# Down projection of a feed-forward layer: direct products against the seven-product form for six of eleven pairs of feature blocks

**Profile.** How to read it: one execution, slowest core, us unless ns; L and a number is a source line. 1 busy time by engine, 2 the same in 40 slices (tenths; PEclk the granted TensorE clock), 3 DMA queues, 4 the chain that set the end, 5 groups by cost and what they waited for, 6 DMA issues and landing times. The chain is left out here.

```text
span 2954.1 us, 60048 instructions
## 1 busy us (share of the span) xinstructions
PE 2784.7 (94%) x24793; PEld 2537.0 (86%) x24793; DVE 1754.9 (59%) x3047; ACT 1073.2 (36%) x2144; POOL 1203.6 (41%) x823
## 2 busy tenths in 40 slices
PE   5999999999998989999999998888989999999997
PEld 4887766666668989999999988878988999999996
DVE  4342245588874776666652278886486666664235
ACT  4511026622224643333321045765454333331012
POOL 2411137733315634444442134875544444443111
PEclk8999989999999999999999999999999999999999
DMA  8546400087753312232365233101332222346322
GB/s 300 204 159 219 142 20 4 32 286 272 275 186 96 120 52 104 101 106 94 113 234 182 75 114 109 43 27 53 89 104 82 101 106 93 114 147 239 126 100 91
DMA packets 232394, 377.86 MB, mean 128 GB/s; under 512 B 14522, under 2 KB 155195, under 8 KB 223668
## 3 DMA queue, kind: packets, MB, share of 16 engines
q1 hardware_dynamic: 200108, 253.95, 25.7%
q0 software_dynamic: 11776, 75.50, 7.1%
q10 hardware_dynamic: 20240, 44.57, 4.1%
HBM read 298.71 MB, written 73.28 MB: 126 GB/s over the span
## 5 line engine op out<-in xcount | busy, mean ns | idle before, releaser
L812 PE MATMUL ps<-HS,w_split 128*128 128x272 f32 x1920 | 272.5, 292 | 22.3 <-ACT sg L1080 10.1
L812 PEld LDWEIGHTS ps<-HS,w_split 128*128 128x128 f32 x1920 | 253.0, 190 | 28.2 <-ACT sg L1080 15.2
L828 PE MATMUL ps<-HS,w_ring 128*128 128x272 f32 x1920 | 272.9, 288 | 0.0
L828 PEld LDWEIGHTS ps<-HS,w_ring 128*128 128x128 f32 x1920 | 253.7, 189 | 0.0
L2392 PEld LDWEIGHTS ps<-HS_in,w_split 128*128 128x128 f32 x1728 | 223.3, 191 | 27.2 <-issue 16.4
L1806 DVE TENSOR_TENSOR Y<-Y,ps 128x272 f32<-128x272 f32 x256 | 112.1, 438 | 224.7 <-PE ps L828 224.7
L2392 PE MATMUL ps<-HS_in,w_split 128*128 128x272 f32 x1728 | 234.3, 294 | 8.5 <-DVE HS_in L2612 8.4
L1421 POOL TENSOR_TENSOR w_split<-w_raw,w_split 128x512 fp32r<-128x512 f32 x120 | 170.5, 1434 | 155.7 <-ACT w_split L1072 155.7
L783 PE MATMUL ps<-HS,w_ring 128*128 128x272 f32 x1296 | 170.9, 292 | 8.7 <-DVE HS L1730 3.8
L783 PEld LDWEIGHTS ps<-HS,w_ring 128*128 128x128 f32 x1296 | 166.5, 190 | 11.3 <-issue 8.4
L1421 POOL TENSOR_TENSOR w_ring<-w_raw,w_ring 128x512 fp32r<-128x512 f32 x40 | 61.6, 1540 | 269.8 <-ACT w_ring L1072 269.8
(11 more groups left out here) (521 smaller groups left out, 6366.2 us busy)
## 6 DMA issues: line engine op xcount, KB each, us to landing
hid_spill<-hid SPq DMA_DIRECT2D x40, 1088.0 KB, 7.3
w_mod_half<-w_mod_in SPq DMA_DIRECT2D x40, 1024.0 KB, 6.5
HS<-hid_spill ACTq DMA_DIRECT2D x32, 1088.0 KB, 10.4
w_raw<-w_ffn_gate_in SPq DMA_DIRECT2D x44, 512.0 KB, 3.9
w_raw<-w_ffn_up_in SPq DMA_DIRECT2D x44, 512.0 KB, 4.4
w_raw<-w_ffn_down_in SPq DMA_DIRECT2D x44, 512.0 KB, 4.3
x_part<-x_spill SPq DMA_DIRECT2D x54, 272.0 KB, 3.0
x_spill<-Y SPq DMA_DIRECT2D x12, 1088.0 KB, 5.6
```

Source lines behind the costliest of these rows:

```text
L812: ins = pe.matmul(psum(U.banks(u)[b]), part_slot(j, a)[:, k, :], token_part(n, j, e)[:, k, :], start=(j < 3 and k == 0 and i == 0), stop=( ...
L828: ins = pe.matmul(down_bank(n), slots[DOWN_SLOT[t]][:, a, d * P:(d + 1) * P], hid_cols(k, t, q)[:, e, :], start=(t == lo and j == 0), stop ...
```

**Starting point.**

| | before |
|---|---|
| median of 3 runs | 2953.28 us (2952.49 to 2963.64) |
| profiled execution's own time | 2956.03 us |
| its span | 2954.1 us |
| TensorE matmuls, busy | 2784.7 us, 94% |
| VectorE busy | 1754.9 us, 59% |
| GpSimd busy | 1203.6 us, 41% |
| ScalarE busy | 1073.2 us, 36% |
| mean granted clock | 0.978 |

**Computes.**

```python
D_MODEL = 1024
D_FF = ((8 * D_MODEL // 3 + 255) // 256) * 256      # 2816
...
def swiglu(h, wg, wu, wd):
    return (jax.nn.silu(h @ wg) * (h @ wu)) @ wd
...
        h = rmsnorm(x, p['norm_ffn_pre'][l]) * (1 + sc_f) + sh_f
        f = swiglu(h, p['w_ffn_gate'][l], p['w_ffn_up'][l], p['w_ffn_down'][l])
        x = x + g_f * rmsnorm(f, p['norm_ffn_post'][l])
```

**Change tried.** Of the eleven pairs of blocks, pairs 3 to 8 go to a seven-product form: two neighbouring pairs and one half of the tokens make a pass, six passes in all, each of seven products over four output blocks. The token parts of that form, differences of hidden values among them, are made one to three units behind the up products that gave them, split, and stored; seven row blocks are loaded per half and pass. The weights of these pairs are combined and split as seven parts. VectorE adds each product into Y, or into a shared buffer that is merged into Y at the end. The other ten blocks stay direct, in chunks of 2, 2 and 6. The core of the diff:

```diff
-CHUNKS = ((0, 2), (2, 4), (4, 8), (8, 12), (12, 16), (16, 22))
+CHUNKS = ((0, 2), (2, 4), (4, 10))
...
+PAIRS = tuple(range(3, NFG - 2))
+NPASS = len(PAIRS)
...
+        def product_bank(p, i, d):
+            return 4 * ((NPROD * p + i) % 2) + d
...
+            def load_pair(m):
+                for u in range(2):
+                    if m == 0:
+                        sp.wait_ge(down_lo, 3 + u)
+                    else:
+                        sp.wait_ge(part_lo, NPROD * (NBATCH + m))
+                    t = 2 * PAIRS[m] + u
+                    sp.dma_start(raw[u][:, :], wd_d[t * P:(t + 1) * P, :]).then_inc(part_in[u], 16)
+
+            def load_tokens(p, h):
+                k, n = p // 2, p % 2
+                if p < 2:
+                    sp.wait_ge(downs, 32 * p + 32)
+                else:
+                    sp.wait_ge(prod, S0 + 4 * NPROD * (p - 2) + (4 * NPROD if h else 16))
+                rows = slice(4, NPROD) if h else slice(0, 4)
+                for a in range(2):
+                    sp.dma_start(HS[:, a, rows, 2 * Q * n:2 * Q * n + 2 * Q].bitcast(F32),
+                                 part_spill[k, n][:, a, rows, :, :].rearrange("p r e q -> p r (e q)")
+                                 ).then_inc(tokens_in[n][h], 16)
...
+            sp.wait_ge(prod, S0)
             load_hid(sp, 1)
             store_hid(END - 1)
-            for t in range(4, NROWS):
+            load_pair(0)
+            load_pair(1)
+            sp.wait_ge(hid_out, 16 * U.stores(END))
+            sp.wait_ge(sum_out, 32 * NPASS * 2)
+            for h in range(2):
+                load_tokens(0, h)
+            load_pair(2)
+            for p in (1, 2):
+                for h in range(2):
+                    load_tokens(p, h)
+            for p in range(3, NPASS):
+                load_pair(p)
+                for h in range(2):
+                    load_tokens(p, h)
+            for t in range(CHUNKS[NCHUNK][0], NROWS - 1):
                 load_down(t)
+            load_last(sp, 0)
+            load_down(NROWS - 1)
+            load_last(sp, 1)
...
+            def halved(p, i):
+                f = NPROD * p + i
+                k, n = p // 2, p % 2
+                pe.wait_ge(part_lo, NPROD * (NBATCH + 2 * k + 1) + i + 1)
+                if i % 4 == 0:
+                    pe.wait_ge(tokens_in[n][i // 4], 32 * k + 32)
+                for d in range(KH):
+                    if f >= 2:
+                        if d % 2 == 0:
+                            pe.wait_ge(products_added, 2 * (f - 2) + d // 2 + 1)
+                    else:
+                        pe.wait_ge(freed, DOWNS if f else DOWNS - 5 + d)
+                    for u in range(2):
+                        for j, (a, e) in enumerate(((0, 0), (0, 1), (1, 0))):
+                            ins = pe.matmul(psum(product_bank(p, i, d)), row_part(2 * k + u, i, a)[:, d * P:(d + 1) * P],
+                                            token_cols(n, i, u, e), start=(i in (0, 1, 4, 5) and u == 0 and j == 0),
+                                            stop=(i in (2, 3, 5, 6) and u == 1 and j == 2), skip_group_check=True)
+                    ins.then_inc(prod, 1)
+
+            for p in range(NPASS):
+                for i in range(NPROD):
+                    halved(p, i)
...
+            def row_high(m, i):
+                block_free(act, m, i)
+                if i in (0, 2, 3):
+                    act.wait_ge(part_in[0 if i == 0 else 1], 16 * (NBATCH + m) + 16)
+                elif i in (1, 4):
+                    act.wait_ge(sums_made, 4 * NBATCH + 2 * m + (2 if i == 1 else 1))
+                else:
+                    act.wait_ge(rows_summed, 2 * m + i - 4)
+                act.activation(row_part(m, i, 0), row_from[i], ACT.Copy).then_inc(part_hi, 1)
+
+            for m in range(NPASS):
+                for i in range(NPROD):
+                    row_high(m, i)
...
+            def sums_low(u):
+                n = U.UNIT[u][3]
+                for x in range(4):
+                    s = SUM_ROW[x]
+                    pool.wait_ge(sum_hi, 4 * U.summed(u) + x + 1)
+                    pool.tensor_tensor(sum_low(s), sum_raw(n, x), sum_high(s).bitcast(F32), ALU.subtract).then_inc(sum_lo, 1)
...
+            def row_low(m, i):
+                pool.wait_ge(part_hi, NPROD * (NBATCH + m) + i + 1)
+                if i in (1, 4):
+                    pool.wait_ge(sums_made, 4 * NBATCH + 2 * m + 2)
+                elif i >= 5:
+                    pool.wait_ge(rows_summed, 2 * m + i - 4)
+                pool.tensor_tensor(row_part(m, i, 1), row_from[i], row_part(m, i, 0).bitcast(F32), ALU.subtract
+                                   ).then_inc(part_lo, 1)
+
+            def row_difference(m, x):
+                if x == 0:
+                    pool.wait_ge(sums_made, 4 * NBATCH + 2 * m + 2)
+                    pool.wait_ge(part_lo, NPROD * (NBATCH + m) + 1)
+                    ins = pool.tensor_tensor(a11, s1_down[:, :], a11, ALU.subtract)
+                else:
+                    pool.wait_ge(rows_summed, 2 * m + 1)
+                    pool.wait_ge(part_lo, NPROD * (NBATCH + m) + 3)
+                    ins = pool.tensor_tensor(a12, a12, a11, ALU.subtract)
+                ins.then_inc(rows_summed, 1)
...
+            def hidden_sums(u, parts):
+                b11, b22, b12, b21 = (gate_buf(U.gate_of(u), i) for i in range(4))
+                n, made = U.UNIT[u][3], U.summed(u)
+                for x in parts:
+                    if x == 0:
+                        dve.wait_ge(muls, 4 * u + 4)
+                        if n and made >= 2:
+                            dve.wait_ge(sum_lo, 4 * (made - 1))
+                        elif not n and made:
+                            dve.wait_ge(sum_out, 32 * made)
+                    if x >= 2:
+                        dve.wait_ge(sum_made, 4 * made + x)
+                    a, b = ((b12, b11), (b22, b12), (b22, sum_raw(n, 0)), (b21, sum_raw(n, 2)))[x]
+                    dve.tensor_tensor(sum_raw(n, x), a, b, ALU.subtract).then_inc(sum_made, 1)
...
+                late = u - 2 if u >= 2 and not n and U.UNIT[u - 2][2] and U.UNIT[u - 2][1] in PAIRS else None
                 if soon:
                     part_sum(m + 1, 2)
                     part_sum(m + 1, 4)
+                if late is not None:
+                    hidden_sums(late, (0, 1))
                 add_b(u)
                 first_beside(u, 0)
                 add_e(u)
+                if late is not None:
+                    hidden_sums(late, (2, 3))
...
+                if late is not None:
+                    hidden_sums(late + 1, (0, 1, 2, 3))
...
+            def row_sums(m):
+                for u in range(2):
+                    dve.wait_ge(part_in[u], 16 * (NBATCH + m) + 16)
+                if m == 0:
+                    dve.wait_ge(hid_lo, 8 + U.lows(END))
+                    dve.wait_ge(sum_lo, 4 * 2 * NPASS)
+                dve.tensor_tensor(s1_down[:, :], a21, a22, ALU.add).then_inc(sums_made, 1)
+                dve.tensor_tensor(a21, a11, a21, ALU.subtract).then_inc(sums_made, 1)
+
+            def add_product(p, i, u):
+                n = p % 2
+                low, high = slice(2 * u, 2 * u + 2), slice(KH + 2 * u, KH + 2 * u + 2)
+                qa, qb = qs(2 * n), qs(2 * n + 1)
+                f = NPROD * p + i
+                b = product_bank(p, i, 2 * u)
+                src = c.ps[:, b:b + 2, 0:Q]
+                dve.wait_ge(prod, S0 + 4 * f + 2 * u + 2)
+                if i >= 4 and i < 6:
+                    dve.wait_ge(products_added, 2 * (f - (3 if i == 4 else 5)) + u + 1)
+                elif p >= 2:
+                    before = f - 2 * NPROD + (5 if i == 0 else 3 if i == 1 else 0)
+                    dve.wait_ge(products_added, 2 * before + u + 1)
+                else:
+                    dve.wait_ge(freed, DOWNS)
+                if i in (0, 5):
+                    y = shared(n)[:, u]
+                else:
+                    y = Y[:, low if i in (2, 6) else high, qa if i in (2, 3) else qb]
+                if i == 0 and p < 2:
+                    ins = dve.tensor_copy(y, src)
+                else:
+                    ins = dve.tensor_tensor(y, y, src, ALU.add)
+                ins.then_inc(products_added, 1)
+
+            def merge(n):
+                dve.wait_ge(products_added, 2 * NPROD * (NPASS - 1 + n))
+                qa, qb = qs(2 * n), qs(2 * n + 1)
+                for rows, cols in ((slice(0, KH), qb), (slice(KH, KD), qa), (slice(KH, KD), qb)):
+                    y = Y[:, rows, cols].rearrange("p (a e) q -> p a e q", a=2)
+                    dve.tensor_tensor(y, y, shared(n), ALU.add).then_inc(merged, 1)
...
+                        if (k, h, d) == (1, 0, 0):
+                            row_sums(0)
+                        if (k, h, d) == (1, 1, 6):
+                            row_sums(1)
                         for q in range(2 * h, 2 * h + 2):
```

(198 more changed lines are left out.)

13 lines of the change are left out of this document (8 added, 5 removed).

**Predicted.** The prediction took TensorE to set the pace in both feed-forward stages. From 2953 us it took 36 for matmuls saved and added 8 (up products), 12 (down products) and 4 (merges, change of phase): 2941 us, range 2918 to 2966.

**After the run.** Change in run time: +0.42%.

| | before | changed |
|---|---|---|
| median of 16 runs | 2956.15 us (2952.49 to 2963.64) | 2970.35 us (2963.08 to 2977.7) |
| ratio, 95% interval | | 1.0042 (1.0034 to 1.0049) |
| profiled execution's own time; span | 2956.03; 2954.1 us | 2965.15; 2963.0 us |
| matmuls | 24793 | 24505 |

The account below looks back on a forecast made before the run.

Parts of the forecast that it names:

- The matmuls saved, 36 us: Down products of both layers: 288 fewer matmuls at a steady 0.125 us each, so 36 us go.
- The up products, 8 us: Up products: VectorE's eight added differences make TensorE wait 0.7 us per block pair, 8 us over twelve.
- The down products: First pass: VectorE waits for the third pair's late load, its additions free banks; 6 us per layer, 12 in all.
- The last 4 us, for merges and the change of phase: Last merges and the change of phase: 4 us added to the time.
- The transfers hold, barely: Seven-product passes: each reads 3.9 MB token parts and 1 MB weights in 21 us, 234 GB/s, which transfers barely sustain.
- The 277 GB/s that the prediction took as reached: Transfer rate reached in the profile before, set against the 234 GB/s a pass needs.
- The way to slower that was named: VectorE falls behind in twelve crowded units, 3 us each, 36 us; with 16 us in down products 2969 us; slower 0.20.

**Why the prediction was wrong.**

The forecast was 2941 us, a small gain; measured were 2970.35 us against 2956.15, slower by 0.42% (ratio 1.0042, 1.0034 to 1.0049). The main cause: new token sums, placed on the in-order queues of ScalarE and VectorE ahead of operations that TensorE waits for, made the up products 11.5 us longer in each layer, 23.0 us in all, which is more than the 12.2 us that the down products gained.

*The matmuls saved, 36 us: right.* There are 288 fewer matmuls, and the seven-product passes run at 400 in 50 us, so each one left out saves 0.125 us.

*The up products, 8 us: wrong, and this is the step that failed.* The prediction priced only VectorE's eight differences per block pair, and only against VectorE's next addition: 0.7 us per pair. Measured were 45.02 us against 42.95 for the four units of a pair, 2.07 us per pair. ScalarE's splits had no term in the sum. Four of them, 1.37 us, stood ahead of the copy that frees a PSUM bank for the next product. With those four moved behind the copy, nothing else changed, the kernel took 2956.5 us against 2957.24 before, and the four units took 43.72 us. With four of VectorE's eight differences left out for five of six pairs instead, it took 2954.41 us, the four units 43.67. With both, it took 2946.31 us against 2959.97 before, the four units 42.58 us, and the up products lasted 440.8 and 442.4 us, as before the change. So VectorE's share was real, but about half (1.35 us of the four units, against 1.30 for ScalarE's order); it reaches TensorE partly through the same copy, because ScalarE comes to the copy only after an addition of VectorE.

*The down products: the mechanism right, the size too small.* Forecast was that GpSimd ends the second pair some 10 us into the first pass, that the third pair's weights are loaded only then, and that VectorE, waiting for them, blocks the additions that free the banks: 6 us a layer. The trace shows GpSimd ending 8.3 us into the pass (1569.08 less 1560.74 us), VectorE waiting 9.35 us in the first layer and TensorE 6.70 and 7.01 us. Not priced was what follows: the matmuls behind the wait run for a time at a lower granted clock, which costs 1.65 us for the first 24 (4.66 less 3.01) and 1.80 us in the second layer. With VectorE's sums of the third pair's weights moved behind the fourth product, nothing else changed, the kernel took 2953.13 us against 2957.24 before, 15 to 17 us less than the changed one. The Trainium skill, page "TensorE: Matmul & The Clock Gate", part 1, says that an idle TensorE falls from 2.4 to 1.2 GHz. The trace agrees: the granted clock was 0.50 from 1574 to 1577 us, nearly all of it spent waiting, and 0.60 in the 4 us behind that.

*The last 4 us, for merges and the change of phase: about right.* The merge of the first half's shared products shows as 1.31 us of waiting in each layer, and the passes begin 1.35 and 0.98 us late, until their first token load has landed: 4.95 us in all.

*The transfers hold, barely: right for the passes themselves, not for their start, and the margin was read too small.* Inside the passes TensorE waited for no transfer; with the sums moved, up to 323 GB/s were moved in 50 us. Only the first token load of a layer came late, as just said. The 277 GB/s that the prediction took as reached were no ceiling: in the kernel before, the first 25 us of that window ran at 405 GB/s and the rest at 150.

*The sum.* 36 us less 23.0 and less 23.8 (of the 36 saved, 12.2 were left in the down products) gives 10.8 us slower; the forecast had 24 us of losses in place of 46.8. The medians are 14.2 us apart; the traces do not locate the other 3.4. The way to slower that was named, VectorE behind by 3 us per pair and 16 us in the down products, gave 2969 us. That this is near the measured time is luck: it had the right stage, but the up products lost 23.0 us in place of 36, on two queues in place of one, and the down products 23.8 in place of 16. With both orders mended the kernel took 2937.31 us, ratio 0.9939 (0.9923 to 0.9956) to the one before: the form itself pays, what surrounded it did not. The up products are still 5.2 us longer in each layer then; that this rest comes from VectorE's second-half differences follows from the kernel that left them out, not from a run with those moved elsewhere. Whether they cost by their place on VectorE's queue or by running beside GpSimd is not separated.

**What to carry to other kernels.**

When side work is added beside a saturated TensorE, list for each queue, not for the busiest engine alone, which new operation stands directly ahead of the one that frees a PSUM bank. ScalarE was busy only 18.42 of 50 us among the up products and still cost 13 to 14 us for four short splits one place too early. And a wait for a load belongs on a queue behind the evictions that do not need it: moving one by three products was worth 15 to 17 us.

**What the runs showed of the hardware.**

A 128x272 difference from SBUF on VectorE took 0.44 us with no GpSimd operation beside it and 1.52 us when one had begun 0.26 us earlier. A TensorE wait of 6.70 us was followed by 24 matmuls in 4.66 us in place of 3.01. Loads from device memory reached 411 GB/s over 4 us in the changed kernel and 405 GB/s over 25 us in the kernel before. In both layers the first pass began 0.09 us after its token load had landed.
